# Turning four stages' normed rows by transposing DMAs instead of by TensorE, in a two-layer conv and attention trunk

## Chip, cores and metric

The kernel runs on all 8 cores of one Trainium2 chip. Each core computes 2048 output tokens of one of the two sequences, with no traffic between cores. The metric is device microseconds (us) of the slowest core.

## What is computed

The reference is two layers of a trunk over 2 x 8192 tokens of width 1024. Layer 0 mixes tokens by a gated short convolution, layer 1 by chunked attention over the own and eight previous chunks of 64; after each comes a SwiGLU feed-forward network (FFN) with 2816 hidden columns. What matters here is how each sub-layer makes its input: rows are divided by their root mean square, then each column gets a scale and a shift that depend on the sequence alone.

```python
def rms_norm(x, g):
    xf = x.astype(jnp.float32)
    y = xf * lax.rsqrt(jnp.mean(xf * xf, axis=-1, keepdims=True) + RMS_EPS)
    return (y * g.astype(jnp.float32)).astype(x.dtype)

def modulate(h, shift, scale):
    return h * (1.0 + scale[:, None, :]) + shift[:, None, :]

def swiglu(h, w_gate_up, w_down):
    g, u = jnp.split(h @ w_gate_up, 2, axis=-1)
    return (jax.nn.silu(g) * u) @ w_down

        h = modulate(rms_norm(x, norm_gains[i, 2]), sh_f, sc_f)
        h = swiglu(h, ffn_w_gate_up[i], ffn_w_down[i])
        x = x + g_f[:, None, :] * rms_norm(h, norm_gains[i, 3])
```

## The kernel before

A core works on 5 tiles of 512 tokens (the first is a halo of 512 tokens for convolution and attention), each of 4 blocks of 128 rows. Stages are named by kind and tile: ("ffn0", 1) is the feed-forward of layer 0 on the second tile, ("attn", 0) the first attention tile. A hand-written list, `ORDER` (`order()`, `ffn0_items()`, `attn_items()`), sets the work of TensorE (PE), ScalarE (ACT) and VectorE (DVE); each engine walks the same list and does its own part of every item. POOL and SP sort their work by places in that list. All waits are semaphores placed by hand, and each engine does its instructions in order.

The input of a stage goes through these steps. SP loads a block of `x` (`load_x`, L1578). ACT squares it and sums (L975, "sq"), POOL makes the reciprocal root (L1471, L1473), ACT writes the normed rows as bf16 into `xn` (L981, "xn"). The four blocks of `xn` are then turned so that columns lie on partitions: an item "tr" is 8 transposes on PE by an identity matrix into PSUM (`tr` in `pe_program`, L806), two chunks of 128 columns over all 512 tokens, and ACT copies them out into `hT`, with the column's scale and shift, in 2 instructions of 128x512 (`tr` in `act_program`, L1004). Four such items make the 8 chunks of `hT`. All matmuls that read `hT` (L814, gate and up products; k and q; L869 for v) wait for its chunks.

In the four stages ("ffn0", 0) to ("ffn0", 3) the weights stay in SBUF. A stage is 22 pairs of gate and up products (8 matmuls of 128x512 each), with the squares and norms of the next tile between them, and then the down projection: for each block of 128 rows, two halves of 512 columns with 22 accumulated matmuls each (`m2`, L847). The "tr" items of the next tile stand one ahead of each block:

```python
    for b in range(NB):
        o += [("tr", nxt, b), ("m2", st, 0, b, 0, JC)]
        o.append(late.pop(0))
        o += [("m2", st, 1, b, 0, JC)]
        o.append(("post", st, b))
```

`late.pop(0)` is a piece of layer 1's modulation on DVE (L1179, fed by POOL's loads, L1447). The two halves of `m2` go to PSUM banks in turn out of six (`MAIN0`); the transposes have two of their own (`TURN0`). A bank is free again when DVE has read it (L1289, `tres`), and that waits for ACT's square of the same bank (L1038, `junk`). `post` then waits for POOL's root (L1485, L1488), adds to `x` on DVE (L1300) and SP stores the block (`store_x`, L1587). After the last block come the gate and up products of the next tile, or k of ("attn", 0).

`hT` is one buffer for all stages but one. `HT_BEFORE[st]` is the last item that reads it before stage `st`: for the stages here the last up product of the tile before, ("u", st before, 21), which stands directly ahead of the down projection. ACT waits for it before it writes `hT`.

Of the kernel before, what the change touches and what calls it, by code (L numbers as in the profile page):

```python
# [10 lines left out]
AF = mybir.ActivationFunctionType  # L11
# [5 lines left out]
NB = 4  # L17
# [17 lines left out]
LAYER_SUB = {"conv": (0, 0), "ffn0": (0, 1), "attn": (1, 0), "ffn1": (1, 1)}  # L35
SOURCE = {"ffn0": "conv", "attn": "ffn0", "ffn1": "attn"}
KINDS = ("conv", "ffn0", "attn", "ffn1")

PARTS = 2
ADA = [("ada", 0, v, p) for v in range(6) for p in range(PARTS)]  # L40
# [274 lines left out]
AT = {item: i for i, item in enumerate(ORDER)}  # L315
# [16 lines left out]
HT_BEFORE = last_users()  # L332
# [175 lines left out]
class Program:  # L508
# [102 lines left out]
    def signals(self):  # L611
        c = self.count

        self.consts = c("consts", 16)
        self.xpre_in = c("xpre_in", 16)
        self.x_in = [c("x_in%d" % s, 16) for s in range(NX + 2)]
        self.x_out = [c("x_out%d" % s, 16) for s in range(NX + 2)]
        self.w_cast = [c("w_cast%d" % s, 16) for s in range(17)]
        self.crow_in = c("crow_in", 16)
        self.mod_in = [c("mod_in%d" % i, 16) for i in range(2)]  # L620
        self.w_load = [c("w_load%d" % s, 16) for s in range(RING)]
        self.w_bf = [c("w_bf%d" % i, 16) for i in range(len(STREAM))]
        self.bias_in = [c("bias_in%d" % i, 16) for i in range(NBIAS)]

        self.mm = c("mm")

        self.c_tanh = c("c_tanh")
        self.crow_tanh = c("crow_tanh")
        self.sq_done = c("sq_done")
        self.xn_done = c("xn_done")  # L630
        self.hT_done = c("hT_done")
        self.hT_by_dve = c("hT_by_dve")
        self.v_copied = c("v_copied")
        self.t1_done = c("t1_done")
        self.vpre_done = c("vpre_done")
        self.h_sq = c("h_sq")
        self.tanh_done = c("tanh_done")
        self.kq_done = c("kq_done")
        self.exp_done = c("exp_done")
        self.ctx_done = c("ctx_done")  # L640

        self.c_done = c("c_done")
        self.crow_done = c("crow_done")
        self.mod_done = c("mod_done")
        self.hpre_done = c("hpre_done")
        self.col_done = c("col_done")
        self.ab_done = c("ab_done")
        self.gcol_done = c("gcol_done")
        self.G_done = c("G_done")
        self.identf_done = c("identf_done")  # L650
        self.carry_done = c("carry_done")
        self.u_done = c("u_done")
        self.t2_done = c("t2_done")
        self.s_done = c("s_done")
        self.act_done = c("act_done")
        self.tres_done = c("tres_done")
        self.x_new = c("x_new")
        self.v_done = c("v_done")
        self.z_done = c("z_done")
        self.bias_masked = c("bias_masked")  # L660
        self.PT_done = c("PT_done")
        self.sum_inv = c("sum_inv")
        self.norm_done = c("norm_done")

        self.set_done = c("set_done")
        self.ms_done = c("ms_done")
        self.rstd_done = c("rstd_done")
        self.hrstd_done = c("hrstd_done")
# [75 lines left out]
    def pe_program(self):  # L744
        e, w = self.nc.tensor, Waits(self.nc.tensor)
        ps, mm, banks = self.ps, self.mm, self.banks
# [51 lines left out]

        def tr(item, turn):
            _, st, i = item  # L800
            w.wait_ge(self.xn_done, (st, NB - 1))
            bank = bank_of(item, turn)
            for kk in range(2):
                kc = 2 * i + kk
                for b in range(NB):
                    ins = e.transpose(out=self.psb(bank)[:, kk * 512 + b * 128:kk * 512 + (b + 1) * 128], in_=self.xn[:, b, kc * 128:(kc + 1) * 128],  # L806
                                      identity=self.ident[:])
            ins.then_inc(mm.sem, mm.add(item))
# [152 lines left out]
    def act_program(self):  # L961
# [3 lines left out]
        def sq(item):  # L965
            _, st, b = item
# [3 lines left out]
            else:  # L970
                w.wait_ge(self.x_in[s], ("pre", st, b))
            before = tr_before.get(st)
            if before:
                w.wait_ge(mm, before)
            e.activation(out=self.xn[:, b, :], in_=self.x[s], func=AF.Square, scale=1.0 / 32, accum_out=self.st(self.pre_col(st, b))).then_inc(  # L975
                self.sq_done.sem, self.sq_done.add((st, b)))
# [15 lines left out]
        def tr(item):  # L992
            _, st, i = item
            L, sub = LAYER_SUB[st[0]]
            w.wait_ge(mm, item)
            for v in range(2):
                w.wait_ge(self.ab_done, ("mod", 3 * sub + v) if L else ("ada", 0, 3 * sub + v, (2 * i + 1) * PARTS // KC))
            if by_vector(st, i):
# [2 lines left out]
                w.wait_ge(mm, HT_BEFORE[st])  # L1001
            for kk in range(2):
                kc = 2 * i + kk
                e.activation(out=self.hT_of(st)[:, kc, :], in_=self.psb(bank[item])[:, kk * 512:(kk + 1) * 512], func=AF.Identity,  # L1004
                             scale=self.AB[:, L, sub, 0, kc:kc + 1], bias=self.AB[:, L, sub, 1, kc:kc + 1]).then_inc(
                    self.hT_done.sem, self.hT_done.add((st, kc)))

# [526 lines left out]
    def sp_program(self):  # L1534
# [48 lines left out]
        def store_x(key):  # L1583
# [2 lines left out]
            w.wait_ge(self.x_new, (st, b, 1))  # L1586
            e.dma_start(out=rows_of(*key)[1], in_=self.x[s]).then_inc(self.x_out[s].sem, self.x_out[s].add(key))  # L1587

        def load_bias(t, h):
            if (t, h) < (1, NBIAS):  # L1590
                w.wait_ge(self.mm, ("u", ("ffn0", RESIDENT - 1), JC - 1))
# [27 lines left out]
        work.append((-1, 2, 2 * NB - 0.5, load_crow, ()))  # L1619
        for i, name in enumerate(KEPT):  # L1620
            work.append((AT[("u", ("ffn0", 1 + i // 2), 7 + 10 * (i % 2))], 4, i, keep_w, (name,)))
        for h in range(NH):
            for t in range(1, N_TILES):
                if h >= NBIAS:
# [145 lines left out]
```

## Time and profile before

| what | value |
|---|---|
| time, median of 3 runs | 1905.96 us (1905.47 to 1908.62) |
| the profiled execution's own time | 1901.7 us |
| its span on the slowest core (core 3) | 1899.9 us (cores 1889.5 to 1899.9) |
| TensorE busy | 1812.1 us, 95% |
| VectorE, ScalarE, GpSimd busy | 54%, 42%, 13% |
| DMA queue of SP / of POOL, share of 16 engines | 39.3% / 31.3% |

The profile is one execution, seen on its slowest core. Start times count from the start of the span. Busy is the time in which at least one instruction of the engine runs. Consecutive matmuls overlap, so what one group of matmuls costs in a dense stream is the distance from its start to the start of the next group, not its own length.

### The profile page before, as it was taken

The page shows a single profiled execution, that of the slowest core. Times are in us where ns is not written, and L with a number is a line of the kernel's source. Part 1 is how long each engine was busy: PE and PEld are TensorE (multiplying, and loading weights), DVE is VectorE, ACT ScalarE, POOL GpSimd, SP SyncE. Part 2 cuts the span into 40 slices and gives each one's busy share as a digit, 9 for nine tenths or more (in the row PEclk, how much of TensorE's full clock was granted, in tenths as well). Part 3 has the DMA queues.
Part 4 walks back from the last instruction along what each step waited for, and adds up shares of the span by engine and source line. Part 5 has one row for each costly group of instructions (what it writes and reads, how often), then busy time and mean ns, then how long its engine had stood idle before and what let it go on. Part 6 is the DMA issues. An engine that isn't in the chain of part 4 may idle for free. (4 is left out here: it accounts for less than half of the span.)

```text
span 1899.9 us, 29756 instructions; the slowest of 8 cores (1889.5 to 1899.9 us)
## 1 busy us (share of the span) xinstructions
PE 1812.1 (95%) x11768; PEld 914.0 (48%) x11768; DVE 1033.6 (54%) x1975; ACT 798.3 (42%) x1552; POOL 245.8 (13%) x491
## 2 busy tenths in 40 slices
PE   1999999999999999999999889999999999999998
PEld 1444444444444444444555435555455554554443
DVE  0566666554544545432774537755677557885442
ACT  3444545422322323244555335654555545544311
POOL 2001112111111111011332110000200001001100
PEclk9999999999999999999999999999999999999999
DMA  9977989977877978369899998534765347533841
GB/s 174 189 173 145 227 178 209 215 158 140 149 154 162 153 165 229 78 215 178 148 198 184 176 300 220 178 121 151 247 220 174 122 159 269 186 116 118 305 148 63
DMA packets 87902, 337.09 MB, mean 177 GB/s; under 512 B 8146, under 2 KB 8274, under 8 KB 70868
## 3 DMA queue, kind: packets, MB, share of 16 engines
q1 hardware_dynamic: 55588, 247.10, 39.3%
q0 software_dynamic: 32176, 88.09, 31.3%
q8 instruction: 93, 1.52, 0.3%
q14 instruction: 45, 0.37, 0.1%
HBM read 379.72 MB, written 69.21 MB: 236 GB/s over the span
## 5 line engine op out<-in xcount | busy, mean ns | idle before, releaser
L814 PE MATMUL ps<-hT,slot 128*128 128x512 bf16 x4512 | 1015.3, 380 | 12.7 <-DMA slot<-wunits 7.3
L814 PEld LDWEIGHTS ps<-hT,slot 128*128 128x128 bf16 x4512 | 426.6, 98 | 505.3 <-issue 8.0
L847 PE MATMUL ps<-slot,act 128*128 128x512 bf16 x1840 | 415.5, 381 | 5.6 <-DVE tres L1289 3.7
L1066 ACT ACTIVATE P<-z,stats 128x640 bf16<-128x640 f32 x256 | 212.0, 828 | 317.3 <-DVE stats L1322 256.2
L847 PEld LDWEIGHTS ps<-slot,act 128*128 128x128 bf16 x1840 | 175.7, 98 | 208.5 <-DVE tres L1289 4.6
L1289 DVE TENSOR_TENSOR tres<-ps,G 128x512 f32<-128x512 f32 x144 | 99.4, 692 | 260.5 <-ACT junk L1038 226.5
L1048 ACT ACTIVATE th<-ps 128x512 f32<-128x512 f32 x198 | 116.6, 589 | 282.0 <-PE ps L814 274.9
L1322 DVE CUSTOM_DVE_ANT_0 z<-ps,bias 128x640 f32<-128x640 f32 x256 | 208.9, 817 | 11.7 <-PE ps L890 7.5
L1242 DVE SCALAR_TENSOR_TENSOR th<-th,ps 128x512 f32<-128x512 f32 x198 | 135.7, 685 | 142.3 <-ACT th L1048 141.3
L1038 ACT ACTIVATE junk<-ps 128x512 bf16<-128x512 f32 x144 | 85.8, 596 | 240.1 <-PE ps L847 237.7
L1330 DVE COPY PT<-ps 128x640 bf16<-128x640 bf16 x256 | 124.5, 486 | 108.2 <-PE ps L900 107.7
L1252 DVE SCALAR_TENSOR_TENSOR act<-th,ps 128x512 bf16<-128x512 f32 x198 | 136.1, 687 | 65.9 <-PE ps L814 61.9
L900 PE MATMUL ps<-small_sb,P 128*128 128x128 bf16 x1280 | 113.4, 219 | 15.2 <-DVE PT L1330 14.2
L900 PEld LDWEIGHTS ps<-small_sb,P 128*128 128x128 bf16 x1280 | 91.5, 98 | 74.2 <-issue 17.2
L1485 POOL TENSOR_SCALAR stats<-stats 128x1 f32<-128x1 f32 x72 | 22.6, 313 | 714.4 <-ACT junk L1038 713.7
L1004 ACT ACTIVATE hT<-ps,AB 128x512 bf16<-128x512 bf16 x120 | 85.8, 772 | 44.4 <-PE ps L806 36.8
L1300 DVE SCALAR_TENSOR_TENSOR x<-tres,stats,x 128x512 f32<-128x512 f32 x126 | 88.8, 748 | 21.5 <-POOL stats L1488 15.4
L981 ACT ACTIVATE xn<-x,stats 128x1024 bf16<-128x1024 f32 x73 | 83.0, 1138 | 10.7 <-POOL stats L1473 10.7
L975 ACT ACTIVATE xn<-x 128x1024 bf16<-128x1024 f32 x73 | 76.3, 1046 | 23.3 <-DMA x<-xa 23.3
L915 PE MATMUL ps<-V,PT 128*128 128x64 bf16 x1280 | 79.3, 193 | 2.5 <-DVE PT L1330 1.5
L1307 DVE CAST V<-ps 128x512 bf16<-128x512 f32 x40 | 27.7, 691 | 82.5 <-PE ps L869 82.5
L1471 POOL TENSOR_SCALAR stats<-stats 128x1 f32<-128x1 f32 x76 | 21.5, 284 | 391.2 <-ACT xn L975 390.5
(87 smaller groups left out, 1281.9 us busy)
## 6 DMA issues: line engine op xcount, KB each, us to landing
slot<-wbf SPq DMA_DIRECT2D x100, 1024.0 KB, 7.4
x<-x SPq DMA_DIRECT2D x139, 512.0 KB, 6.1
slot<-wunits POOLq DMA_DIRECT2D x28, 1024.0 KB, 19.1
wbf<-wlater POOLq DMA_DIRECT2D x23, 1024.0 KB, 14.5
bias<-bias_t SPq DMA_DIRECT2D x64, 320.0 KB, 5.2
x<-xa SPq DMA_DIRECT2D x28, 512.0 KB, 13.0
slot<-wlater POOLq DMA_DIRECT2D x12, 1024.0 KB, 27.7
x<-wmod POOLq DMA_DIRECT2D x48, 256.0 KB, 5.4
```

The lines of the kernel that those rows point to most:

```text
L814: ins = e.matmul(ps[:, bank, :], lhsT=W[:, kc, c0:c0 + 128], rhs=hT[:, kc, :], start=(kc == 0), stop=(kc == KC - 1))
L847: ins = e.matmul(ps[:, bank, :], lhsT=lhsT, rhs=W[:, j - j0, :], start=(j == 0), stop=(j == last - 1))
L900: ins = e.transpose(out=self.psb(bank)[:, j * 128:(j + 1) * 128], in_=self.P[:, i % 3, j * 128:(j + 1) * 128], identity=self.ident[:])
L1004: e.activation(out=self.hT_of(st)[:, kc, :], in_=self.psb(bank[item])[:, kk * 512:(kk + 1) * 512], func=AF.Identity, scale=self.AB[:, L, s ...
L1048: e.activation(out=self.th[:, j % 2, :], in_=ps[:, bank[item], :], func=AF.Tanh, scale=0.5).then_inc(self.tanh_done.sem, self.tanh_done.ad ...
L1066: e.activation(out=self.P[:, i % 3, :], in_=self.z[:, i % 2, :], func=AF.Exp, bias=self.st(96 + i % 3), scale=-1.0, accum_out=self.st(104 ...
L1242: e.scalar_tensor_tensor(out=th, in0=th, scalar=1.0, in1=ps[:, bank[("g", st, j)], :], op0=ALU.add, op1=ALU.mult).then_inc(self.s_done.sem ...
L1252: e.scalar_tensor_tensor(out=self.act[:, j, :], in0=th, scalar=0.5, in1=ps[:, bank[item], :], op0=ALU.mult, op1=ALU.mult).then_inc(self.ac ...
L1289: e.tensor_tensor(out=part(st, n, b), in0=ps[:, bank[key], :], in1=gate_rows(st)[:, n * 512:(n + 1) * 512], op=ALU.mult).then_inc(self.tre ...
L1300: e.scalar_tensor_tensor(out=half, in0=part(st, n, b), scalar=self.st(c + 12), in1=half, op0=ALU.mult, op1=ALU.add).then_inc(self.x_new.se ...
L1322: e.tensor_tensor_reduce(out=self.z[:, i % 2, :], in0=self.scores(t, i), in1=self.bias[:, s, :], scale=-1.0, scalar=3.0e38, op0=ALU.add, o ...
L1330: e.tensor_copy(out=self.PT[:, i % 2, :], in_=self.psb(bank[item])[:, 0:640]).then_inc(self.PT_done.sem, self.PT_done.add((t, i)))
```

## The change

For the stages in `BY_DMA`, ("ffn0", 1), ("ffn0", 2), ("ffn0", 3) and ("attn", 0), PE makes no transposes. SP issues four transposing DMAs, one for each block of 128 rows of `xn`, straight into `hT` (`turn`), as soon as all four normed blocks are there and the last up product has read the old `hT`. Each counts up the new semaphore `hT_turned`. ACT's "tr" items stay where they are in its order, wait for all four DMAs, and scale and shift the chunks of `hT` in place. The squares of the stage after, which overwrite `xn`, wait for the DMAs too.

```diff
--- before.py
+++ after.py
@@ -35,6 +35,7 @@
 LAYER_SUB = {"conv": (0, 0), "ffn0": (0, 1), "attn": (1, 0), "ffn1": (1, 1)}
 SOURCE = {"ffn0": "conv", "attn": "ffn0", "ffn1": "attn"}
 KINDS = ("conv", "ffn0", "attn", "ffn1")
+BY_DMA = (("ffn0", 1), ("ffn0", 2), ("ffn0", 3), ("attn", 0))
 
 PARTS = 2
 ADA = [("ada", 0, v, p) for v in range(6) for p in range(PARTS)]
@@ -630,6 +631,7 @@
         self.xn_done = c("xn_done")
         self.hT_done = c("hT_done")
         self.hT_by_dve = c("hT_by_dve")
+        self.hT_turned = c("hT_turned", 16)
         self.v_copied = c("v_copied")
         self.t1_done = c("t1_done")
         self.vpre_done = c("vpre_done")
@@ -798,6 +800,8 @@
 
         def tr(item, turn):
             _, st, i = item
+            if st in BY_DMA:
+                return
             w.wait_ge(self.xn_done, (st, NB - 1))
             bank = bank_of(item, turn)
             for kk in range(2):
@@ -970,7 +974,9 @@
             else:
                 w.wait_ge(self.x_in[s], ("pre", st, b))
             before = tr_before.get(st)
-            if before:
+            if before and before[1] in BY_DMA:
+                w.wait_ge(self.hT_turned, (before[1], NB - 1))
+            elif before:
                 w.wait_ge(mm, before)
             e.activation(out=self.xn[:, b, :], in_=self.x[s], func=AF.Square, scale=1.0 / 32, accum_out=self.st(self.pre_col(st, b))).then_inc(
                 self.sq_done.sem, self.sq_done.add((st, b)))
@@ -992,7 +998,10 @@
         def tr(item):
             _, st, i = item
             L, sub = LAYER_SUB[st[0]]
-            w.wait_ge(mm, item)
+            if st in BY_DMA:
+                w.wait_ge(self.hT_turned, (st, NB - 1))
+            else:
+                w.wait_ge(mm, item)
             for v in range(2):
                 w.wait_ge(self.ab_done, ("mod", 3 * sub + v) if L else ("ada", 0, 3 * sub + v, (2 * i + 1) * PARTS // KC))
             if by_vector(st, i):
@@ -1001,7 +1010,8 @@
                 w.wait_ge(mm, HT_BEFORE[st])
             for kk in range(2):
                 kc = 2 * i + kk
-                e.activation(out=self.hT_of(st)[:, kc, :], in_=self.psb(bank[item])[:, kk * 512:(kk + 1) * 512], func=AF.Identity,
+                turned = self.hT[:, kc, :] if st in BY_DMA else self.psb(bank[item])[:, kk * 512:(kk + 1) * 512]
+                e.activation(out=self.hT_of(st)[:, kc, :], in_=turned, func=AF.Identity,
                              scale=self.AB[:, L, sub, 0, kc:kc + 1], bias=self.AB[:, L, sub, 1, kc:kc + 1]).then_inc(
                     self.hT_done.sem, self.hT_done.add((st, kc)))
 
@@ -1586,6 +1596,12 @@
             w.wait_ge(self.x_new, (st, b, 1))
             e.dma_start(out=rows_of(*key)[1], in_=self.x[s]).then_inc(self.x_out[s].sem, self.x_out[s].add(key))
 
+        def turn(st, b):
+            w.wait_ge(self.xn_done, (st, NB - 1))
+            w.wait_ge(self.mm, HT_BEFORE[st])
+            e.dma_start(out=self.hT[:, :, b * 128:(b + 1) * 128], in_=self.xn[:, b, :], transpose=True).then_inc(
+                self.hT_turned.sem, self.hT_turned.add((st, b)))
+
         def load_bias(t, h):
             if (t, h) < (1, NBIAS):
                 w.wait_ge(self.mm, ("u", ("ffn0", RESIDENT - 1), JC - 1))
@@ -1619,6 +1635,9 @@
         work.append((-1, 2, 2 * NB - 0.5, load_crow, ()))
         for i, name in enumerate(KEPT):
             work.append((AT[("u", ("ffn0", 1 + i // 2), 7 + 10 * (i % 2))], 4, i, keep_w, (name,)))
+        for st in BY_DMA:
+            for b in range(NB):
+                work.append((AT[HT_BEFORE[st]], 1, b, turn, (st, b)))
         for h in range(NH):
             for t in range(1, N_TILES):
                 if h >= NBIAS:
```

How the instructions stand now, at three places of the first such stage, the down projection of ("ffn0", 0). `slot_..` are weight buffers (the number is a buffer's), `act` the hidden columns, `small_sb` holds the identity matrix. Lines of the changed kernel are up to 19 higher.

**TensorE**, from the last up products into the second block, before:

```order
L814 MATMUL ps<-hT,slot_61 128x512 x32
L806 MATMUL ps<-small_sb,xn 128x128 x8
L847 MATMUL ps<-slot_62,act 128x512 x8
L847 MATMUL ps<-slot_63,act 128x512 x8
L847 MATMUL ps<-slot_64,act 128x512 x6
L847 MATMUL ps<-slot_56,act 128x512 x8
L847 MATMUL ps<-slot_57,act 128x512 x8
L847 MATMUL ps<-slot_65,act 128x512 x6
L806 MATMUL ps<-small_sb,xn 128x128 x8
L847 MATMUL ps<-slot_62,act 128x512 x8
```

and now:

```order
L818 MATMUL ps<-hT,slot_61 128x512 x32
L851 MATMUL ps<-slot_62,act 128x512 x8
L851 MATMUL ps<-slot_63,act 128x512 x8
L851 MATMUL ps<-slot_64,act 128x512 x6
L851 MATMUL ps<-slot_56,act 128x512 x8
L851 MATMUL ps<-slot_57,act 128x512 x8
L851 MATMUL ps<-slot_65,act 128x512 x6
L851 MATMUL ps<-slot_62,act 128x512 x8
```

The eight transposes ahead of each block of rows are gone (4 groups in the stage, 16 in all); the matmuls around them follow each other directly.

**ScalarE**, from the last tanh of the gate products on, before:

```order
L1048 ACTIVATE th<-ps 128x512 [waits act_done,mm] x4
L1004 ACTIVATE hT<-ps,AB 128x512 [waits mm]
L1004 ACTIVATE hT<-ps,AB 128x512
L1038 ACTIVATE junk,stats<-ps 128x512 [waits h_sq,mm] x2
L1004 ACTIVATE hT<-ps,AB 128x512 [waits mm]
L1004 ACTIVATE hT<-ps,AB 128x512
L1038 ACTIVATE junk,stats<-ps 128x512 [waits h_sq,mm] x2
```

and now:

```order
L1058 ACTIVATE th<-ps 128x512 [waits act_done,mm] x4
L1014 ACTIVATE hT<-hT,AB 128x512 [waits mm,hT_turned]
L1014 ACTIVATE hT<-hT,AB 128x512
L1048 ACTIVATE junk,stats<-ps 128x512 [waits h_sq,mm] x2
L1014 ACTIVATE hT<-hT,AB 128x512 x2
L1048 ACTIVATE junk,stats<-ps 128x512 [waits h_sq,mm] x2
L1014 ACTIVATE hT<-hT,AB 128x512 x2
```

The number and places of the instructions are the same. The first pair waits for `hT_turned` in place of a transposing group, the later pairs for nothing, and the squares (`junk`) stand behind them.

**SP**, from the loads and stores ahead of the stage on, before:

```order
L1587 DMA x<-x 128x1024 [waits x_new]
L1578 DMA x<-x 128x1024 [waits x_out1]
L1578 DMA x<-x 128x1024 [waits xn_done] x4
L1587 DMA x<-x 128x1024 [waits x_new]
L1578 DMA x<-x 128x1024 [waits x_out2]
L1587 DMA x<-x 128x1024 [waits x_new]
L1578 DMA x<-x 128x1024 [waits x_out3]
```

and now:

```order
L1597 DMA x<-x 128x1024 [waits x_new]
L1588 DMA x<-x 128x1024 [waits x_out1]
L1588 DMA x<-x 128x1024 [waits xn_done] x4
L1602 DMA_TRANSPOSE hT<-xn 128x8x128 [waits mm]
L1602 DMA_TRANSPOSE hT<-xn 128x8x128 x3
L1597 DMA x<-x 128x1024 [waits x_new]
L1588 DMA x<-x 128x1024 [waits x_out2]
L1597 DMA x<-x 128x1024 [waits x_new]
L1588 DMA x<-x 128x1024 [waits x_out3]
```

Four DMAs stand between the last load of `x` ahead of the down projection and the first store of its results. Their shape, 8 pieces of 128 elements on each of 128 partitions, is seen in the row.

## Rows read from the trace of the kernel before

**Rows 1.** The page: busy time of each engine, its share of the span, instructions.

```profile
PE 1812.1 (95%) x11768; PEld 914.0 (48%) x11768; DVE 1033.6 (54%) x1975; ACT 798.3 (42%) x1552; POOL 245.8 (13%) x491
```

**Rows 2.** Windows: length, busy us per engine, granted clock, DMA share, GB/s.

```profile
core 3: us, PE busy (x) PEld busy (x) DVE busy (x) ACT busy (x) POOL busy (x), PEclk, DMA share, GB/s
0.00:380.00 380.00, 337.71 (x2154) 168.17 (x2155) 200.87 (x380) 175.19 (x307) 66.15 (x140) 0.98 0.90 189
380.00:861.00 481.00, 478.56 (x2343) 222.61 (x2342) 220.18 (x345) 146.33 (x257) 67.10 (x137) 1.00 0.72 160
```

**Rows 3.** Groups of PE instructions: busy us, mean ns, idle before and releasers.

```profile
L806 PE MATMUL ps<-small_sb,xn 128*128 128x128 bf16 x608 | 45.6, 223 | 2.4 <-ACT hT L1004 1.7 <-DVE tres L1289 0.7
```

**Rows 4.** Timeline of PE, FFN 0 tile 0, down projection: start, length, what, idle before.

```profile
430.13 0.61 PE L806 MATMUL ps<-small_sb,xn 128*128 128x128 bf16 x8
430.57 9.66 PE L847 MATMUL ps<-slot,act 128*128 128x512 bf16 x44
440.07 0.61 PE L806 MATMUL ps<-small_sb,xn 128*128 128x128 bf16 x8
...
460.40 9.66 PE L847 MATMUL ps<-slot,act 128*128 128x512 bf16 x44
469.90 76.14 PE L814 MATMUL ps<-hT,slot 128*128 128x512 bf16 x352
```

**Rows 5.** Timeline of ScalarE and VectorE in the first block of that stage.

```profile
430.78 1.45 ACT L1004 ACTIVATE hT<-ps,AB 128x512 bf16<-128x512 bf16 x2 [1.58 <-PE ps L806]
...
435.52 0.60 ACT L1038 ACTIVATE junk<-ps 128x512 bf16<-128x512 f32 x1 [3.30 <-PE ps L847]
...
436.30 0.69 DVE L1289 TENSOR_TENSOR tres<-ps,G 128x512 f32<-128x512 f32 x1 [3.87 <-ACT junk L1038]
...
442.04 1.42 DVE L1300 SCALAR_TENSOR_TENSOR x<-tres,stats,x 128x512 f32<-128x512 f32 x2 [0.29 <-POOL stats L1488]
```

**Rows 6.** Windows: the four blocks of that stage, columns as in rows 2.

```profile
430.13:440.07 9.94, 9.94 (x53) 4.75 (x52) 3.83 (x7) 2.14 (x4) 1.71 (x3) 1.00 0.42 52
440.07:450.01 9.94, 9.94 (x53) 4.76 (x52) 3.94 (x6) 2.72 (x6) 1.46 (x3) 1.00 0.82 168
450.01:459.96 9.95, 9.95 (x54) 4.76 (x52) 3.94 (x6) 2.71 (x6) 2.11 (x4) 1.00 0.63 138
459.96:469.90 9.94, 9.94 (x53) 4.76 (x52) 3.94 (x6) 2.72 (x6) 1.45 (x3) 1.00 1.02 206
```

**Rows 7.** DMA from 430 to 470 us: queues and issues (count, KB, us to landing).

```profile
q0 software_dynamic: 1600, 3.11, 53.6%
q1 hardware_dynamic: 676, 2.50, 18.3%
...
wbf<-wlater POOLq DMA_DIRECT2D x2, 1024.0 KB, 11.9
```

**Rows 8.** The page: DMA issues over the whole span (count, KB each, median us to landing).

```profile
slot<-wbf SPq DMA_DIRECT2D x100, 1024.0 KB, 7.4
...
x<-wmod POOLq DMA_DIRECT2D x48, 256.0 KB, 5.4
```

**Rows 9.** Timeline of SP's queue around that stage.

```profile
383.40 33.37 SPq L1578 DMA_DIRECT2D x<-x  x5
443.48 0.32 SPq L1587 DMA_DIRECT2D x<-x  x1
448.58 0.32 SPq L1578 DMA_DIRECT2D x<-x  x1
```

**Rows 10.** Timeline of PE and SP's queue at the first attention output projection.

```profile
1065.05 0.73 SPq L1587 DMA_DIRECT2D x<-x  x1
...
1086.37 0.32 SPq L1578 DMA_DIRECT2D x<-x  x1
...
1090.33 1.90 PE L814 MATMUL ps<-hT,slot 128*128 128x512 bf16 x8 [2.02 <-DMA slot<-wbf]
...
1099.62 2.72 PE L847 MATMUL ps<-slot,ctxT 128*128 128x512 bf16 x6 [7.40 <-DMA slot<-wbf]
```

## The prediction

> **What bounds the kernel now.** I read the page's busy times first: PE is busy for 1812.1 of 1899.9 us, the next engine for 54% [rows 1]. Then the span in pieces, since the change touches only the four resident FFN stages: from 380 to 861 us PE is busy for 478.56 of 481 us at a granted clock of 1.00, while the DMA engines have a share of 0.72 [rows 2]. So in just this part nothing but PE's own stream of instructions sets the time; what is taken out of the stream is gained, as long as the matmuls behind it find their data and a free bank. The timeline shows it row by row: transposes, 44 matmuls, transposes, with no idle time in brackets, up to the next tile's first product at 469.90 us [rows 4]. The other engines wait: in a block of 9.94 us ACT works 2.1 to 2.7 us and DVE 3.8 to 3.9 us [rows 6].
>
> **What is removed.** A group of 8 transposes starts at 430.13 and the matmuls behind it at 430.57: 0.44 us [rows 4]. (Its own length, 0.61 us, overlaps; over the kernel 608 transposes are busy for 45.6 us [rows 3], which would be 0.60 us for 8.) Four stages with four groups each: 16 x 0.44 = 7.0 us, all on PE and all on the path that sets the end. Nothing else leaves the path.
>
> **What is added on ScalarE.** Nothing in number. A pair of scalings takes 1.45 us out of PSUM [rows 5]. Out of SBUF no row has this form; for the same 512 columns a square takes 0.60 us [rows 5], so a pair lies between 1.2 and 1.45 us. I keep 1.45. It is hidden either way by the 7 us in which ACT is idle in each block.
>
> **What is added on SP.** 16 DMA issues. A plain one takes 0.32 us, and SP has nothing to issue between 416.8 (the last of five loads) and the first store at 443.48 us [rows 9]; the next load is at 448.58. The other three stages have the same gap. The four DMAs read `xn`, which is complete (the last norm stands four product pairs ahead), so the last up product, ending at about 430.2 us, is what they wait for. A load or store behind them is late only if they take over 13 us, and then what is late are stores, and loads that ACT needs only in the next gate and up products, over 20 us later.
>
> **What is added on the DMA engines, and who waits.** Call T the time from the last up product to the landing of the fourth transposing DMA. ACT is in order: its first pair of scalings waits for T, and the squares of the down projection stand behind it. DVE's read of a bank waits for the square, and the bank is free only then. PE doesn't wait for any of this at once, because the halves go round six banks: six halves of 22 matmuls fit before it needs the first bank again. Without transposes a block takes 440.07 - 430.57 = 9.50 us [rows 4], so the seventh half starts 28.5 us after the last up product. The first bank is free at T + 1.45 (scalings) + 0.78 (from the start of a square to the start of the read, 435.52 to 436.30) + 0.69 (the read) [rows 5] = T + 2.9. **The limit is T = 25.6 us.** Behind it ACT has, with T at the limit, 4 x 1.45 + 6 squares of about 0.8 (with reading the sum) = 10.6 us to the last scalings, done at 36.2, where the next tile's first product comes at 38.0: the same limit holds there, with 1.8 us to spare. DVE needs two reads and the two additions of 1.42 us in a block, plus about 1 us for POOL's root (4 us in all) and doesn't come later than ACT by enough to matter. Above the limit each stage loses T - 25.6, and from T = 27.4 on (7.0 / 4 above the limit) the change is a loss.
>
> T itself has no row: nothing in this trace transposes by DMA. Bounds from the nearest rows:
> - Lowest: the four move 1 MB together; plain 1024 KB loads from SP land after 7.4 us in the median [rows 8].
> - One at a time, each as slow as a 256 KB load that POOL issues (5.4 us [rows 8]): 21.6 us.
> - Highest: every piece of 128 elements (256 bytes) costs as much as an average packet of SP's queue does here. 18.3% of 16 engines x 40 us = 117 us for 676 packets is 0.173 us for one [rows 7]; 4096 pieces on 16 engines are 256 each: 44.3 us.
>
> I take T at about 15 us, between the first two: these are whole transfers of the same bytes, issued back to back, and the engines have room then (a share of 0.42 in the first 10 us after the up products and 0.82 in the second [rows 6]). On size alone the Trainium skill sides with the lowest bound: "Advanced Engine Details and Errata", section "X-Bar Transpose (TRN2)", says that transposing DMAs run as fast as regular ones; by that T would be 7.4 us and the sum the same. No row here shows it.
>
> **The sum.** 16 x 0.44 us removed, all else covered while T < 25.6: -7.0 us, 0.37%. On the profiled execution's own time that is 1901.7 - 7.0 = 1894.7 us. That execution was 4.3 us quicker than the median of the runs, so on the median: 1905.96 - 7.0 = **1898.9 us**. About 0.2% (3.8 us) is what a measurement of this kernel can tell from no change.
>
> **Rivals.**
> 1. *Each 256-byte piece is a packet of its own.* T = 44.3 us as above. Every stage then stalls PE by 18.7 us at its seventh half: 4 x 18.7 - 7.0 = +67.8 us, **1973.7 us**. For it: a piece is never longer than 128 elements in the new instructions' shape, and no row shows what a transfer in such short pieces costs. Against it: the average packet of rows 7 carries 3.7 KB (2.50 MB / 676), so most of its 0.173 us may be its bytes. The Trainium skill has a rule that speaks for this side: "VectorE: DVE Perf Modes", section "The three transpose paths", gives 1309 ns for a 128x128 transpose by DMA against 390 ns by TensorE; taken one after another, 32 of them would be an estimated 41.9 us and the time 1964. The trace has 0.44 us for eight of TensorE's in its stream, far below that 390, so such figures may be latencies of one alone. Chance 17%. It decides from T = 27.4 on.
> 2. *Slower by other traffic.* One at a time (21.6 us), and stretched by what POOL sends in the same stretch: a 1 MB cast issued in the first block, 11.9 us to landing [rows 7]. T = 33.5, PE stalls 7.9 us a stage: 4 x 7.9 - 7.0 = +24.6 us, **1930.6 us**. For it: the share of 0.82 to 1.02 from 440 us on [rows 6]. Against it: both a serial price and a full stretch are needed. Chance 11%.
> 3. *Gained and given back.* At the first attention output projection PE waits 2.0 and 7.4 us for weights [rows 10], since SP stood from 1065.8 to 1086.4 us ahead of a load of `x`, with the DMA engines full. If what fills them ran by its own clock, PE would come there 7.0 us sooner and wait 7.0 us longer: **1906.0 us**. Against it: POOL's casts and SP's loads are released by PE's own items, so they all come sooner by the same 7.0. A T of 26.4 to 28.3 us ends in the same place. Together 9%.
>
> The change does what it says: the instructions of PE are fewer by 128, and their results aren't needed elsewhere.
>
> **How the numbers follow.** Forecast 63%, rival 3 (within 0.2%) 9%, rival 2 11%, rival 1 17%. Faster by over 0.2%: 63%; within: 9%; slower: 28%. The forecast's own range is 1895.5 to 1902: at the low end the waits of rows 10 shrink by a third as well, at the high end 3 us are lost to late loads. To hold 8 in 10 the range must reach rival 2, and leaves out rival 1: **1895.5 to 1931 us**.
>
> **What would show it.** Right: no transposing matmuls between 430 and 830 us; blocks of 9.50 us in all four stages without idle time between them; the fourth transposing DMA landed less than 25.6 us after the last up product; ACT idle ahead of its first scaling for about T, then squares in quick succession; the next tile's first product 38.0 us after the last up product; the waits of rows 10 about as long, 7 us sooner. Wrong: PE idle ahead of the seventh half, released by DVE's read (rivals 1 and 2, told apart by T, and by whether it changes from stage to stage with POOL's traffic); or the waits of rows 10 longer by the 7 us (rival 3); or a clock granted below 1.00 in stages where it was 1.00.

## The result, and the profile after

The changed kernel took 1900.03 us in the median of its six runs, the kernel before, in the same rounds, 1908.17 us; 1898.9 us had been forecast. The ratio of the two is 0.9962, with a 95% interval of 0.9946 to 0.9978: 0.38% or 7.2 us faster, with 4.2 to 10.3 us inside the interval, where 7.0 us had been forecast. Its profiled execution took 1900.88 us, with a span of 1898.7 us on its slowest core, core 5; the other cores lie between 1884.5 and 1893.5 us. (The medians are over all six runs; ratios and intervals leave out those in which the cores of one die ran at a lower clock; in r1_change below two runs with one pair of cores at 0.98 are still among those counted.)

The total came out as forecast. The profile shows more: the removal is worth what was said, and part or all of it is given back on single cores. First the page, of core 5:

```profile
PE 1805.7 (95%) x11640; PEld 906.5 (48%) x11640; DVE 1031.2 (54%) x1975; ACT 797.9 (42%) x1552; POOL 245.6 (13%) x491
...
q1 hardware_dynamic: 72484, 251.30, 41.7%
...
x<-x SPq DMA_DIRECT2D x139, 512.0 KB, 8.0
...
wbf<-wlater POOLq DMA_DIRECT2D x23, 1024.0 KB, 20.4
...
x<-wmod POOLq DMA_DIRECT2D x48, 256.0 KB, 9.4
```

PE has lost 6.4 us of busy time [rows 1]. SP's queue has 72484 packets where it had 55588: 16896 more, 1056 for each of the 16 DMAs, which is one for each of the 1024 pieces of 256 bytes and 32 more, which carry next to nothing (4.20 MB were added in all, and the pieces are 4.19). And three kinds of transfer that have nothing to do with the transposes land later: POOL's 1 MB casts after 20.4 us in the median, SP's blocks of `x` after 8.0, the modulation loads `x<-wmod` after 9.4 (it was 5.4 [rows 8]).

On core 1 nothing went wrong. Its timeline of SP (start, length of the issue of all four):

```profile
425.09 7.04 SPq L1602 DMA_TRANSPOSE hT<-xn  x4
...
539.04 12.71 SPq L1602 DMA_TRANSPOSE hT<-xn  x4
...
653.00 12.94 SPq L1602 DMA_TRANSPOSE hT<-xn  x4
...
766.97 5.53 SPq L1602 DMA_TRANSPOSE hT<-xn  x4
```

From one stage to the next it is 113.95, 113.96 and 113.97 us; before it was 115.74 (430.13 to 545.87 and so on), so 1.78 us are gained in a stage, four times 0.445. The four issues take 5.5 to 12.9 us, not 4 x 0.32. ScalarE's first scaling in each stage, on the same core:

```profile
437.19 1.52 ACT L1014 ACTIVATE hT<-hT,AB 128x512 bf16<-128x512 bf16 x2 [13.23 <-DMA hT<-xn]
...
555.62 1.52 ACT L1014 ACTIVATE hT<-hT,AB 128x512 bf16<-128x512 bf16 x2 [17.69 <-DMA hT<-xn]
...
669.84 1.52 ACT L1014 ACTIVATE hT<-hT,AB 128x512 bf16<-128x512 bf16 x2 [17.96 <-DMA hT<-xn]
...
774.39 1.52 ACT L1014 ACTIVATE hT<-hT,AB 128x512 bf16<-128x512 bf16 x2 [8.55 <-DMA hT<-xn]
```

T, from SP's first issue to the scaling, is 12.1, 16.6, 16.8 and 7.4 us; over all cores 12 to 25 us in the first three stages and 7.3 to 7.9 in the fourth, in which POOL issues no cast. The pair of scalings takes 1.52 us. Behind T, ACT's order is as forecast: scalings, a square, and DVE's read of the first bank 2.2 us after the scaling began, on core 5:

```profile
451.72 1.52 ACT L1014 ACTIVATE hT<-hT,AB 128x512 bf16<-128x512 bf16 x2 [19.93 <-DMA hT<-xn]
453.15 0.57 ACT L1048 ACTIVATE junk<-ps 128x512 bf16<-128x512 f32 x1
...
453.90 0.69 DVE L1299 TENSOR_TENSOR tres<-ps,G 128x512 f32<-128x512 f32 x1 [18.88 <-ACT junk L1048]
```

PE never waits in a down projection: on every core the 176 matmuls follow each other in 38.15 us. But on core 5 the gate and up products do, behind the second stage's T of 24.7 us:

```profile
432.73 38.15 PE L851 MATMUL ps<-slot,act 128*128 128x512 bf16 x176
...
544.47 3.63 PE L818 MATMUL ps<-hT,slot 128*128 128x512 bf16 x16 [1.07 <-DVE th L1252]
547.93 38.15 PE L851 MATMUL ps<-slot,act 128*128 128x512 bf16 x176
...
664.36 4.98 PE L818 MATMUL ps<-hT,slot 128*128 128x512 bf16 x16 [5.22 <-DVE th L1252]
669.18 38.15 PE L851 MATMUL ps<-slot,act 128*128 128x512 bf16 x176
...
821.12 7.07 PE L818 MATMUL ps<-hT,slot 128*128 128x512 bf16 x32
```

The 5.22 us are a wait for DVE, and DVE stood 12.90 us for a modulation load:

```profile
662.47 1.22 DVE L1189 CUSTOM_DVE_ANT_0 x<-x,c_row 128x1024 bf16<-128x1024 bf16 x1 [12.90 <-DMA x<-wmod]
```

Over the kernel DVE waits 48.8 us for these loads on core 5 (12.4 on the core shown of before, and 16 to 29 on the other cores of after), and PE waits 11.8 us for DVE ahead of gate and up products, where it was 2.4. Of these 11.8, 3.71 lie at 410 us, ahead of the first transposing DMA, and are not the change's; 6.65 lie behind one. The 5.22 us cost more than their length: in the 4.9 us behind them the granted clock is 0.71, and the 16 matmuls take 4.82 us to the next group, where 3.46 is the rule (544.47 to 547.93). On core 1 PE waits 0.6 us for DVE, and it ends at 1884.5 us.

What this is worth is best read from the **four stages** together, from the first down projection to the first product behind the fourth. Before, that is 386.57 us on every core; on core 3 from 430.57 us [rows 4] to

```profile
817.14 7.07 PE L814 MATMUL ps<-hT,slot 128*128 128x512 bf16 x32
```

In the changed kernel it is 379.87 us on six cores, 6.70 less (the first group of transposes stands ahead of it), 381.03 on core 0, and on core 5, from 432.73 to 821.12, 388.4 us. So the core that ends last gained nothing here, but lost 1.8 us. It came out level by what lies behind the four stages, 1077.6 us against 1082.8 on core 3 of before, a stretch in which the change alters no instruction. Nor is all of its distance to core 1 the change's: of 14.2 us, 7.8 were there at the first down projection (432.73 against 424.89).

### The profile page after: what moved, and what is told of

The parts are those of the page before. It is cut to its first block and busy times, and to the rows that moved or that the text cites. A ratio compares the mean times of both kernels' runs of the same rounds, so it can differ in the third digit from the quotient of the medians.

```text
span 1898.7 us, 29523 instructions; the slowest of 8 cores (1884.5 to 1898.7 us)
## 1 busy us (share of the span) xinstructions
PE 1805.7 (95%) x11640; PEld 906.5 (48%) x11640; DVE 1031.2 (54%) x1975; ACT 797.9 (42%) x1552; POOL 245.6 (13%) x491
## 3 DMA queue, kind: packets, MB, share of 16 engines
q1 hardware_dynamic: 72484, 251.30, 41.7%
## 5 line engine op out<-in xcount | busy, mean ns | idle before, releaser
L818 PE MATMUL ps<-hT,slot 128*128 128x512 bf16 x4512 | 1018.8, 381 | 22.9 <-DVE th L1252 11.8
L818 PEld LDWEIGHTS ps<-hT,slot 128*128 128x128 bf16 x4512 | 427.0, 98 | 518.2 <-issue 14.2
L851 PE MATMUL ps<-slot,act 128*128 128x512 bf16 x1840 | 410.2, 379 | 5.2 <-DVE tres L1299 3.7
L1495 POOL TENSOR_SCALAR stats<-stats 128x1 f32<-128x1 f32 x72 | 22.1, 308 | 686.5 <-ACT junk L1048 684.7
L1189 DVE CUSTOM_DVE_ANT_0 x<-x,c_row 128x1024 bf16<-128x1024 bf16 x48 | 58.5, 1218 | 48.8 <-DMA x<-wmod 48.8
L1014 ACT ACTIVATE hT<-ps,AB 128x512 bf16<-128x512 bf16 x88 | 62.7, 771 | 40.5 <-PE ps L810 30.8
## 6 DMA issues: line engine op xcount, KB each, us to landing
wbf<-wlater POOLq DMA_DIRECT2D x23, 1024.0 KB, 20.4
x<-xa SPq DMA_DIRECT2D x28, 512.0 KB, 12.3
```

Source lines behind the costliest of these rows:

```text
L818: ins = e.matmul(ps[:, bank, :], lhsT=W[:, kc, c0:c0 + 128], rhs=hT[:, kc, :], start=(kc == 0), stop=(kc == KC - 1))
L851: ins = e.matmul(ps[:, bank, :], lhsT=lhsT, rhs=W[:, j - j0, :], start=(j == 0), stop=(j == last - 1))
```

## The experiments

Two questions: is the limit of 25.6 us real, which the change never reached; and what gives the gain back on some cores: that the squares, and with them DVE, POOL and the loads that they release, are **held** until T, or the **traffic** of the short packets. All ratios are to the kernel before on the same chip, with 95% intervals.

| kernel | ratio to before | interval |
|---|---|---|
| e1_no_dma | 0.9950 | 0.9926 to 0.9974 |
| e2_late_scale | 0.9963 | 0.9931 to 0.9995 |
| e3_dma_late | 1.0140 | 1.0081 to 1.0200 |
| e4_dma_twice | 1.0083 | 1.0054 to 1.0112 |
| e5_casts_moved | 0.9991 | 0.9981 to 1.0000 |
| e6_both | 0.9972 | 0.9962 to 0.9983 |
| e7_before_casts_moved | 1.0004 | 0.9994 to 1.0014 |
| e8_hold_only | 1.0012 | 0.9993 to 1.0030 |
| r1_change | 1.0017 | 0.9983 to 1.0051 |
| r2_both (e6_both again) | 0.9962 | 0.9948 to 0.9977 |
| r3_no_dma (e1_no_dma again) | 0.9955 | 0.9915 to 0.9995 |
| e9_hold_short | 0.9965 | 0.9953 to 0.9977 |

The first four ran on one chip, the next four on a second, the last four on a third.

**e1_no_dma: what the removal is worth.** `turn` is not called, and nobody waits for it (the edits that take out the two waits are not shown):

```diff
         for st in BY_DMA:
-            for b in range(NB):
-                work.append((AT[HT_BEFORE[st]], 1, b, turn, (st, b)))
```

> The 16 transposing DMAs and every wait for them are left out; ScalarE scales what lies in hT from the stage before, so the four stages compute on old rows, and nothing of the 16 groups of transposes comes back. It prices the removal alone. Theory 'TensorE's stream' (7.0 us removed, and the rest of the change all but free): 7.0 us faster than the kernel before (ratio 0.9963), each of the four stages 113.96 us long instead of 115.74, and TensorE's waits for VectorE in the gate and up products back to the 0.6 to 3 us of before. Rival 'something else was gained': the ratio comes out clearly other than 0.9963, by over 2 us.

Measured: 0.9950, and again 0.9955 on another chip; 7.0 us would be 0.9963, inside both intervals. DVE's wait for the modulation loads is that of before, on its slowest core:

```profile
L1185 DVE CUSTOM_DVE_ANT_0 x<-x,c_row 128x1024 bf16<-128x1024 bf16 x48 | 58.4, 1217 | 12.1 <-DMA x<-wmod 12.1
```

All cores have their four stages in 379.87 us. So the removal gives the 7 us, and nothing besides can be told from them.

**e4_dma_twice: the limit.** SP waits for the four DMAs and makes them again (the code that makes the first four is not shown):

```diff
+            w.wait_ge(self.hT_turned, (st, -1))
             e.dma_start(out=self.hT[:, :, b * 128:(b + 1) * 128], in_=self.xn[:, b, :], transpose=True)
```

> Each stage's four transposing DMAs are made, awaited by SP, and made once more with the same data. Theory 'issue and packets': four cost SP 5.5 to 6 us when nothing disturbs and land 7.7 us after the up products in the quiet fourth stage, so eight land there after about 15.4 us, hidden; in the first three stages T is 24 to 38 us, and TensorE stands T - 25.6 us ahead of the seventh half: 0 to 20 us more in all than the change, the longer waits for x<-wmod included. Rival 'free behind cover': the time is that of the change within 1 us.

Measured: 1.0083, about 25 us above e1_no_dma's time on the same chip (1.33% of 1900). On core 1, second stage, SP's queue, ScalarE's first scaling and PE:

```profile
537.49 26.89 SPq L1604 DMA_TRANSPOSE hT<-xn  x4
567.79 5.27 SPq L1608 DMA_TRANSPOSE hT<-xn  x4
```

```profile
574.91 1.52 ACT L1014 ACTIVATE hT<-hT,AB 128x512 bf16<-128x512 bf16 x2 [38.54 <-DMA hT<-xn]
```

```profile
537.30 28.65 PE L851 MATMUL ps<-slot,act 128*128 128x512 bf16 x132
577.84 12.52 PE L851 MATMUL ps<-slot,act 128*128 128x512 bf16 x44 [11.88 <-DVE tres L1299]
```

T is 574.91 - 537.49 = 37.4 us, PE stands for 11.88 us ahead of the last 44 matmuls, released by DVE's read `tres`: a limit of 25.5 us. The down projection takes 52.9 us instead of 37.99, 3.0 more than the wait accounts for: in the first 4.2 us behind it the granted clock is 0.50, the lower of its two levels (1.2 GHz). There are seven more such stalls, on five cores in all: T of 34.7 us with 9.20 us of stall (core 7), 28.7 with 3.19 and 29.0 with 3.47 (core 0), down to 25.9 with 0.37 (core 6). All give 25.5. Where T was under it (16 us in the fourth stage, 20 to 25 in the first) PE did not wait. The rival of a free ride falls. But cores without such a stall lose time as well: DVE waits 46 to 68 us for modulation loads, PE 7 to 20 us for DVE. Against the change's ratio (0.9962, on another chip) the 23 us are somewhat over the 0 to 20 expected.

**e3_dma_late: a long T without more traffic.** The DMAs wait 19.0 us longer:

```diff
             w.wait_ge(self.mm, HT_BEFORE[st])
+            w.wait_ge(self.mm, ("m2", HT_BEFORE[st][1], 1, 1))
```

> The transposing DMAs wait for the second half of the second block as well, 19.0 us after the last up product. Theory 'limit of 25.6 us' (six banks): T, from the last up product to ScalarE's first scaling, is 19.0 plus 7.7 to 19 us, so 26.7 in the fourth stage and 31 to 38 in the first three; TensorE stands ahead of the seventh half for T - 25.6 us, released by VectorE's read, 6 to 12 us in each of the first three and 1 in the fourth. In all 12 to 30 us slower than the change, 6 to 24 slower than before. Rival 'slack elsewhere': the stall is not T - 25.6 but smaller, because TensorE waits at another place, or catches up.

Measured: 1.0140, 27 us slower than before, more than the 6 to 24 expected. On core 0, first stage:

```profile
451.99 5.63 SPq L1603 DMA_TRANSPOSE hT<-xn  x4
```

```profile
432.75 28.65 PE L851 MATMUL ps<-slot,act 128*128 128x512 bf16 x129
463.50 9.67 PE L851 MATMUL ps<-slot,act 128*128 128x512 bf16 x43 [2.10 <-DVE tres L1299]
```

The DMAs, now clear of the first cast, are issued in 5.63 us and done in 8.6 us; the scaling comes at 460.57, 27.6 us after the last up product, and PE stands 2.10 us: 25.5 again, as in all 32 stages of the eight cores. The stalls at the banks are 0.6 to 2.8 us in a stage, because T was shorter than expected. Most of the loss came from where I had not looked for it:

```profile
L1189 DVE CUSTOM_DVE_ANT_0 x<-x,c_row 128x1024 bf16<-128x1024 bf16 x48 | 58.5, 1218 | 76.7 <-DMA x<-wmod 76.7
```

DVE waits 76.7 us for modulation loads, and PE 30.9 us for DVE. A hold of 27 us costs far more by the work that it pushes together than by the banks.

**e2_late_scale: the DMAs without the hold.** The scalings stand behind the squares of the third block:

```diff
     for b in range(NB):
-        o += [("tr", nxt, b), ("m2", st, 0, b, 0, JC)]
+        if b == NB - 1:
+            o += [("tr", nxt, i) for i in range(NB)]
+        o.append(("m2", st, 0, b, 0, JC))
```

> The DMAs as in the change, but all four pairs of scalings of a stage stand behind the squares of the third block, 28.5 us after the last up product, so that no square, no root on GpSimd and no read of a bank is held by a transposing DMA. Theory 'held squares': in the changed kernel ScalarE stands 13 to 25 us, VectorE and GpSimd stand behind it, and their casts and modulation loads then come in a crowd; VectorE waits 16 to 49 us for x<-wmod and lets TensorE wait up to 6.6 us. Without the hold these waits fall to the 5 to 12 us of before, ScalarE does not wait for the DMA at all, and the kernel is 1 to 3 us faster than the change, 7 us faster than before. Rival 'traffic': the 4096 short packets a stage delay the loads by themselves; then x<-wmod still takes 8 to 12 us to land, VectorE waits as long as in the change and the time is that of the change.

Measured: 0.9963, but a run is either at 1889 to 1895 us or at 1905 to 1908. Six of eight cores have clean stages of 113.96 us, with waits for `x<-wmod` of 9 to 21 us. Core 5 of the profiled execution shows the other kind. SP's queue, windows of 5 us (columns as in rows 2), and PE:

```profile
544.55 29.90 SPq L1604 DMA_TRANSPOSE hT<-xn  x4
```

```profile
545.00:550.00 5.00, 5.00 (x25) 2.29 (x24) 1.63 (x4) 0.69 (x2) 0.96 (x2) 1.00 1.24 125
550.00:555.00 5.00, 5.00 (x25) 2.29 (x24) 2.09 (x4) 0.69 (x2) 0.88 (x3) 1.00 1.47 69
```

```profile
544.35 38.15 PE L853 MATMUL ps<-slot,act 128*128 128x512 bf16 x176
589.10 81.28 PE L820 MATMUL ps<-hT,slot 128*128 128x512 bf16 x352 [6.59 <-ACT hT L1016]
```

The same four DMAs that take SP 5.5 us in a quiet stage take 29.9 us here and are there after 43.6 us, next to a cast issued at 549.56 us and modulation loads; the DMA engines show a share of 1.24 to 1.47 while they move 125 and then 69 GB/s. PE waits 6.59 us for ScalarE's `hT`. In the four stages core 5 loses 13 us and core 4 7 us, the others nothing. So there is a cost of traffic that holding nothing doesn't remove, and it falls on single cores. The time was that expected, 7.0 us under before, but not the path: no wait for `hT` had been expected, and the waits for `x<-wmod` did not fall to 5 to 12 us.

**e5_casts_moved, e7_before_casts_moved, e6_both: the casts out of the way.** One line, put into the change, into the kernel before, and into e2_late_scale:

```diff
-        beside += [("m2", ("ffn0", t), 0, b) for t in range(RESIDENT) for b in (0, 2)]
+        beside += [("m2", ("ffn0", t), 0, b) for t in range(RESIDENT) for b in (1, 3)]
```

> The change, with POOL's two 1 MB casts of each down projection moved from the ends of the first and third block's first half (4.75 and 23.75 us after the last up product) to those of the second and fourth (14.25 and 33.25 us). Theory 'the DMAs and POOL's casts slow each other': where the transposing DMAs run alone they land 7 to 9 us after the up products (the fourth stage), beside a cast after 12 to 25 us, on single cores 40. With the casts out of their way T is 7.5 to 10 us in all four stages, TensorE never waits for hT, the long waits of single cores go, and the time is 2 to 5 us under that of the change and within 2 us of the kernel without DMAs (ratio to before about 0.995). Rival 'modulation loads and reads of x are enough to slow them': T stays 12 us and more in the first three stages and the time is that of the change.

> The kernel before, transposes on TensorE, with nothing but the two casts of each down projection moved as in e5_casts_moved. A control: if moving the casts is worth something by itself, it shows here. Both theories expect the time of the kernel before within 1 us (ratio 0.9995 to 1.0005), since no wait for those casts is in its trace.

> Casts moved as in e5_casts_moved and scalings late as in e2_late_scale. If the held squares cost something of their own, this is faster than e5_casts_moved, by up to 2 us, and VectorE's waits for x<-wmod fall from 15 to 20 us to the 7 to 12 of the kernel before. If T of 8 us is short enough, it is equal to e5_casts_moved within 1 us.

Measured, e7: 1.0004, as expected; the casts' place alone is worth nothing. e5: T fell to 8.7 to 14.7 us in the first three stages (7.5 to 8.2 in the fourth), yet the time is 0.9991, not the 0.995 expected: DVE still waits 18 to 43 us for modulation loads, and five of eight cores lose 1.4 to 6.7 us in the four stages. T was not the 7.5 to 10 us expected either, but that a T of 12 us and more was the whole cost falls here. e6: 0.9972, 3.6 us faster than e5 and 5.3 us faster than before, with every stage on every core 113.96 us long. Its slowest core:

```profile
L820 PE MATMUL ps<-hT,slot 128*128 128x512 bf16 x4512 | 1014.9, 380 | 7.9 <-DMA slot<-wunits 7.3 <-DVE th L1254 0.6
```

```profile
L1191 DVE CUSTOM_DVE_ANT_0 x<-x,c_row 128x1024 bf16<-128x1024 bf16 x48 | 58.5, 1219 | 15.8 <-DMA x<-wmod 15.8
```

PE waits 0.6 us for DVE, and DVE 15.8 us for the loads (7.6 to 23 over the cores, where 7 to 12 had been expected). The two kernels differ only in the hold, so a hold of 9 to 15 us in the first three stages costs 3.6 us beside the DMAs.

**e8_hold_only and e9_hold_short: the hold without traffic.** As e1_no_dma, but ScalarE's first scaling waits for a half of the down projection, 19.0 us (e8) or 9.5 us (e9) after the last up product:

```diff
             if st not in BY_DMA:
                 w.wait_ge(mm, item)
+            elif i == 0:
+                w.wait_ge(mm, ("m2", HT_BEFORE[st][1], 1, 1))
```

> No transposing DMAs (old rows are scaled, as in e1_no_dma), but ScalarE's first scaling of each of the four stages waits for the second half of the second block, 19.0 us after the last up product, so squares, roots and reads of banks are held as long as by the DMAs, without their traffic. Theory 'held squares': VectorE's waits for x<-wmod grow from the 6 to 12 us of e1_no_dma to 15 to 30, and the time lies 1 to 4 us above that of e1_no_dma. Rival 'only traffic costs': waits and time are those of e1_no_dma within 1 us. TensorE must not wait ahead of the seventh half in either case, since 19.0 is under the limit of 25.6 us.

> e8_hold_only with the hold cut from 19.0 to 9.5 us (the wait is for the second half of the first block); no DMAs, old rows scaled. If VectorE's modulation work is pushed into a crowd only by a long hold, this is within 1 us of r3_no_dma and its waits for x<-wmod are 6 to 15 us, where 19.0 us of hold gave 16 to 48. Rival 'any hold costs in proportion': about half of e8_hold_only's cost, 3 to 5 us above r3_no_dma.

Measured: with 19.0 us of hold and not one transposing DMA the whole gain is gone, 1.0012. On the slowest core:

```profile
L818 PE MATMUL ps<-hT,slot 128*128 128x512 bf16 x4512 | 1018.8, 381 | 16.9 <-DVE th L1250 7.6 <-DMA slot<-wunits 6.7 <-DVE G L1271 2.6
```

```profile
L1187 DVE CUSTOM_DVE_ANT_0 x<-x,c_row 128x1024 bf16<-128x1024 bf16 x48 | 58.5, 1219 | 47.8 <-DMA x<-wmod 47.8
```

Four of eight cores have waits for the loads of 43 to 48 us and lose 2.0 to 7.8 us in the four stages, some another 2 to 3 us at the gate rows `G` behind the fourth; the other four have 16 to 23 us and lose nothing in the four. With 9.5 us the ratio is 0.9965, beside 0.9955 for no hold on the same chip and inside its interval; no core loses anything in the four stages, and the loads are waited for as before, 4 to 16 us:

```profile
L1187 DVE CUSTOM_DVE_ANT_0 x<-x,c_row 128x1024 bf16<-128x1024 bf16 x48 | 58.4, 1218 | 14.8 <-DMA x<-wmod 14.8
```

So without the DMAs a hold of 9.5 us costs nothing that can be told, and one of 19.0 the whole gain. The 9.5 us are no safe mark for the change, as e5 against e6 shows: beside the DMAs' traffic holds of 9 to 15 us cost 3.6 us. How hold and traffic divide the loss on core 5 of the change is not measured. The expectation of 1 to 4 us above e1_no_dma was too low: the ratios lie 0.6% apart, though on two chips; e6_both, on e8's own chip and with all the DMAs, is 7.6 us faster than e8.

**r1_change, r2_both, r3_no_dma: side by side.**

> The change itself, unedited, on one chip with the three next to it. Theory 'hold and traffic': 2 to 5 us above the kernel without DMAs, with runs that differ among themselves by 5 us and more, since single cores meet a long T; ratio to before 0.996 to 0.999. Rival 'the change costs nothing beside its gain': it equals the kernel without DMAs within 1 us.

> e6_both once more (casts moved, scalings late), beside the change. It should be 2 to 4 us faster than the change and 5 to 6 us faster than before (ratio 0.997), and its runs should lie within 3 us of each other.

> e1_no_dma once more: no transposing DMAs, old rows scaled. The floor: 7.0 us under the kernel before, ratio 0.9963. If e6_both stands within 2 us of it, the DMAs are as good as free there.

Measured: r3 0.9955 and r2 0.9962 repeat; r1 came out at 1.0017, with an interval that reaches from 0.9983 to 1.0051. Beside the two named above (1918 and 1919 us), which carry the ratio above 1, its runs are three at 1893 to 1895 us, as good as r3's, and two at 1902 to 1904. That the change is faster therefore rests on the first comparison; on this chip it was not measured clear of no change, and the expected ratio of 0.996 to 0.999 is not decided by it. For r2 the ratio came as expected, but its runs lie 7 us apart and not 3. e6_both is the version to take: faster than before on two chips beyond its interval, and within 2 us of the kernel without DMAs. Against the best runs of the change it gains nothing; on this chip its five counted runs lie between 1890 and 1897 us.

## Why the prediction held, and what in it did not

- **The bound and what is removed: right.** PE's stream sets the stage; 0.44 us a group, 7.0 in all, is what core 1's stages and e1_no_dma show (1.78 us a stage).
- **The limit of T: right, shown by e3 and e4.** Forecast 25.6 us from the six banks; 40 stalls of 0.37 to 11.88 us all give 25.5.
- **T: about 15 us, between 7.4 and 21.6: right in size, 12 to 19 in the first three stages, 7.3 to 7.9 in the quiet one, and once 24.7, above the range.** What I took for one range is two cases: alone the four land like a plain megabyte [rows 8], beside POOL's casts they take 12 us and more. That plain rate is what the Trainium skill says ("Advanced Engine Details and Errata", "X-Bar Transpose (TRN2)"), and the fourth stage agrees with 7.4 us; how long a plain megabyte would have taken beside the casts was not measured. The highest bound had its price wrong: the 16896 packets added about 0.024 x 16 x 1899 = 730 us to the time of SP's queue (41.7% against 39.3%, on different cores), an estimate of 0.043 us for one and not 0.173. By the Trainium skill's "VectorE: DVE Perf Modes", "The three transpose paths", 32 blocks one after another would be an estimated 41.9 us; 7.4 us for 32 is 0.23 us for a block, so they are not taken one after another at 1309 ns.
- **SP: its price was left open; harmless on most cores.** The prediction named only the plain 0.32 us and a bound of 13 us for all four. An issue takes 1.4 us, and up to 3.2 on core 1 beside a cast. On core 4 the four took up to 14.2 us, over that bound, and nothing was lost in the four stages; on core 5 they took 19.1 us once, and what late stores and loads cost there is not separated.
- **Costed at nothing and wrong: the hold.** The prediction followed the wait from ScalarE to the banks and back to PE, and said of DVE only that it "doesn't come later than ACT by enough to matter". It left out what DVE and POOL do in between: DVE's modulation pieces stand behind its reads of the banks, POOL's loads and casts behind the roots. Held for 19 us (e8) they come in a crowd, the loads are late in the next gate and up products, and PE waits for DVE there. Rival 2 had the right stretch (other traffic) but the wrong place of the wait: in the change no stall came at the seventh half; it came at `th`, in the gate and up products behind.
- **Also at nothing: the clock.** The prediction counts a stall as its length, though it names a lower clock among its signs. Behind 5.22 us on core 5 the granted clock fell to 0.71 and 1.4 us more were lost; in e4, behind 11.88 us, it fell to 0.50 and 3.0 us more were lost.
- **Rival 3** (the gain eaten by the weight waits at the first attention output projection) did not occur: the two waits of rows 10 come to 8.4 us on core 5 and 7.4 to 9.7 on the others, where they were 9.4 on core 3 of before and 6.4 to 10.3 on the others.

So the gain in the stream is shown, and that 7.0 us met a measured 7.2 is in part luck. The step "all else covered" held on six of eight cores of the profiled execution; on the one that set its time the four stages gained nothing. The other counted runs of the comparison (1895 to 1899 us) have no profile; that their last cores lost less is likely, argued and not shown. Why some cores and executions meet a T of 25 or 44 us and others with the same program don't was not settled: the cast, the modulation load and the four DMAs then overlap by a few us more, but what in them slows the others so much no run here isolates.

## What to carry to other kernels

When an in-order engine is made to wait, follow not only the engine that sets the time but everything that stands behind the wait on each engine, down to the transfers that it releases; then put the new wait as late as its result allows (here 28.5 us later, in three lines) and keep big transfers out of its way. Measure the hold alone, with the traffic left out, and the traffic alone, with the hold left out: here either could eat the gain, the hold in e8's ratio and the traffic in three of e2's eleven counted runs, and neither shows at the bank where the first stall was expected. And a forecast that agrees to the tenth is no proof of its steps: look at the core that ends last, whether it gained where the change was made.

## What the hardware showed that I had not expected

- Four transposing DMAs of 128x1024 bf16 (1 MB, in 256-byte pieces) from SP cost it 5.5 to 6 us to issue (1.4 us each) and are usable 7.3 to 8 us after the first issue with no cast beside them, about as fast as a plain 1 MB load (7.4).
- With a casting DMA and modulation loads of POOL beside them they took 12 to 25 us, once 43.6 us with 29.9 us of issue (7.5 us each), and in that stretch everything moved at 69 to 125 GB/s with the DMA share above 1.
- POOL's 1 MB casts land later too, after 16.0 to 20.4 us in the median over the cores, not 11.3 to 15.2. That alone doesn't show the DMAs' traffic: in e8, with the hold and no transposing DMA, it is 16.9 to 19.7. What the traffic alone adds is not settled: 17.6 to 19.9 in e6 against 13.7 to 18.0 in e7, on one chip, but 15.7 to 17.1 in r2 against 12.3 to 19.1 in r3, on another.
- Behind a stall of 11.88 us TensorE ran its first 4.2 us at a granted clock of 0.50.
- Scaling 128x512 bf16 out of SBUF in place takes ScalarE 0.80 us; out of PSUM it was 0.77 us. The square of 128x512 out of PSUM takes 0.60.
